# Early keys of a chunk: a VectorE copy of the scaled keys instead of a GpSimd product

## The chip, the cores and the metric
One Trainium2 chip, all eight cores. Each core computes one batch element of the layer, with the same program and its own data; the cores exchange nothing. The metric is the device time in microseconds (us) of the slowest core. TensorE, VectorE, ScalarE, GpSimd and SyncE are PE, DVE, ACT, POOL and SP in the rows; PEld is TensorE's weight load.

## What is computed
One hybrid decoder layer over 2048 tokens of width 1024. A combined projection feeds sliding-window attention and a gated linear recurrence (HGRN2: 4 heads, head width 128). Then follow the output projection, cross-attention to 256 memory tokens, a SwiGLU block and the final norm. The change lies in the recurrence, which the reference writes in chunks of 64 tokens:

```python
q, k, v, g = qc, kc, vc, gc                  # silu(q), 1 - f, i, log f
b = cumsum(g)
o_inter = (q * exp(b)) @ state
scores  = sum_d q[t,d] * k[s,d] * exp(b[t,d] - b[s,d])     # for s <= t
o_intra = scores @ v
state   = exp(b_last) * state + (k * exp(b_last - b)).T @ v
```

The kernel uses chunks of 128 tokens, measures `b` from the middle of the chunk, and so factors the scores into (q·exp(b)) times (k·exp(−b)): scaled queries QT and scaled keys KT, both bf16.

## The kernel before
The sequence is cut into 4 groups of 512 tokens. The mixing phase (to about 350 us) runs over 8 halves (`half(hi)`), each with two items `a = 2*hi` and `b = 2*hi + 1`; an item is one head of one group, four chunks of 128 tokens side by side in a tile of 128 × 512. The second part of an item's work (scores, output, state) is done in the next half, as items `c` and `d`. Cross-attention (to about 500 us) and the SwiGLU block follow; they use none of the tiles that the change touches.

Nothing is scheduled by a compiler: each engine has its own program (`pe_program`, `act_program`, `dve_program`, `pool_program`, `sp_program`) whose order is written out by hand. Engines wait for each other on semaphores that count the instructions of a kind (`Tally`), and each buffer notes who filled it and who gave it back (`Buf.take`, `fill`, `full`, `back`).

For an item i in a half:
- ScalarE writes the keys into TH (`hg_key`), later EN = exp(−b) and LG = exp(b) (`hg_exp`, L1085 and L1086).
- VectorE (`hg_gate`) writes KT = TH × EN (L1511, 128 × 512, bf16 from f32), QT = SQ × LG (L1517), and two small decays DEC (L1522, L1524). `gate(a)` is followed on VectorE by the work of slot 4 (an eviction, a rotary step or part of a norm); `gate(b)` is followed by part of a norm (`half_norm`, L1362, in halves other than 1 and 7) and by `swa_att`, which writes AT (L1550) and so gives PSUM bank 6 back to TensorE for the next attention product (L735). After that come mask products PT (L1540) and evictions (L1380 for the cross-attention weights of half 7).
- GpSimd (`hg_early`) writes KE, the first 64 columns of each chunk of the same product TH × EN (L1841, 128 × 256). TensorE (`hg_A`, L670) multiplies KE and a zero block with the first 64 query columns of a chunk, and the whole KT (L672) with the other 64. It does so in the next half.

On GpSimd the two products of a half stand ahead of the next half's first six weight loads (`load`, L1833, DMAs issued from GpSimd's queue), and the scaled states SGB (L1856) follow the loads. SyncE issues the loads of x and of the memory, and the copies of the rotary rows.

Of the kernel before, what the change touches and what calls it, by code (L numbers as in the profile page):

```python
# [9 lines left out]
ALU = mybir.AluOpType  # L10
# [45 lines left out]
class Tally:  # L56


    def __init__(self, nc, name, book, step=1):
        self.name = name  # L60
        self.sem = nc.alloc_semaphore(name)
        self.log = book.setdefault(name, {})
        self.n = 0
        self.step = step
# [207 lines left out]
def ring_units(hi):  # L272

    lst = []
    for s in range(10):
        for work in works(hi, s):
            if work[0] == "kv":
                lst += [("kv", 2 * work[1] + k) for k in range(2)]
            elif work[0] == "xa":
                lst += [("xq", work[1] + k) for k in range(2 if work[1] % 2 == 0 else 0)]  # L280
            elif work[0] != "hv":
                lst.append(work)
    return lst
# [42 lines left out]
class Plan:  # L326


    def __init__(self, nc, book):
        self.T = {}  # L330
        for name in (
            "none",
            "pe_sum", "pe_proj", "pe_att", "pe_hg",
            "act_sq", "act_r", "act_copy", "act_exp", "act_gate", "act_sin", "act_set",
            "dve_h", "dve_x", "dve_rope", "dve_ang", "dve_mask", "dve_mix", "dve_scan", "dve_state", "dve_copy", "dve_set",
            "dve_gate", "dve_sq", "pool_state", "pool_gate", "pool_sq",
        ):
            self.T[name] = Tally(nc, name, book)
        for name in ["in_prm", "in_cst", "in_pos", "in_mem", "out_y", "in_kr", "in_qr0", "in_qr1", "in_qr2", "in_qr3", "out_kv", "in_xk", "in_xv"] + ["in_x0%d" % c for c in range(8)] + ["in_x%s%d" % (s, k) for s in ("1", "0r", "2", "3s", "2r", "3") for k in range(2)]:
            self.T[name] = Tally(nc, name, book, 16)  # L340
        for i in range(NSLOT + 2):
            self.T["w%d" % i] = Tally(nc, "w%d" % i, book, 16)

        def bufs(name, n):
            return [Buf("%s%d" % (name, i), book, self.T) for i in range(n)]

        self.ps = bufs("ps", 8)
        self.w = bufs("w", NSLOT + 2)
        self.h1 = bufs("h1", 2)
        self.nq = bufs("nq", 4)  # L350
        self.xq, self.xt = bufs("xq", 2), bufs("xt", 2)
        self.nr = bufs("nr", 1)[0]
        self.th, self.sq, self.lg, self.en = bufs("th", 2), bufs("sq", 2), bufs("lg", 2), bufs("en", 2)
        self.ro, self.sg, self.fq = bufs("ro", 2), bufs("sg", 2), bufs("fq", 8)
        self.vr, self.qt, self.kt, self.kd = bufs("vr", 2), bufs("qt", 2), bufs("kt", 2), bufs("kd", 2)
        self.pt, self.e, self.qc = bufs("pt", 4), bufs("e", 2), bufs("qc", 1)[0]
        self.ke = bufs("ke", 2)
        self.at, self.ra, self.den = bufs("at", 2), bufs("ra", 1)[0], bufs("den", 1)[0]
        self.att, self.rec = bufs("att", 2), bufs("rec", 2)
        self.qa, self.ka, self.va = bufs("qa", 1)[0], bufs("ka", 2), bufs("va", 2)  # L360
        self.xe, self.xo, self.gs = bufs("xe", 4), bufs("xo", 2), bufs("gs", 2)
        self.bufs = (self.ps + self.w + self.h1 + self.nq + [self.nr] + self.th + self.sq + self.lg + self.en + self.ro + self.sg + self.fq
                     + self.vr + self.qt + self.kt + self.kd + self.ke + self.pt + self.e + [self.qc] + self.at + [self.ra, self.den]
                     + self.att + self.rec + [self.qa] + self.ka + self.va + self.xe + self.xo + self.gs + self.xq + self.xt)
        self.bank = {}
        self.turn = 0
# [609 lines left out]
def act_program(nc, M, P):  # L976
    act, T, PS = nc.scalar, P.T, P.ps
# [66 lines left out]
    def hg_tanh(i):  # L1044
        j, pb = i % 2, P.bank["hf", i]
        act.wait_ge(*PS[pb].full(("hf", i)))
        act.wait_ge(*P.th[j].take(i))
        act.wait_ge(*T["pool_gate"].at(i - 2))
        act.activation(out=M.TH[j][:, :], in_=M.PS[pb][:, :], func=AF.Tanh, scale=0.5).then_inc(*T["act_gate"].tick(("tanh", i)))
        PS[pb].back(("hf", i), T["act_gate"])  # L1050

# [71 lines left out]
    def att_sq(hp):  # L1123
        act.wait_ge(*P.at[hp % 2].full(hp))
        act.wait_ge(*P.en[1].take(("aq", hp)))
        act.wait_ge(*T["pool_gate"].at(2 * hp + 1))
        act.activation(out=M.AQ[:, :, :], in_=M.AT[hp % 2][:, :, :], func=AF.Square).then_inc(*T["act_sq"].tick())
        P.en[1].fill(("aq", hp), T["act_sq"])

# [223 lines left out]
def dve_program(nc, M, P):  # L1353
    dve, T, PS = nc.vector, P.T, P.ps
# [152 lines left out]
    def hg_gate(i):  # L1507
        j, t = i % 2, T["dve_gate"]
        dve.wait_ge(*T["act_gate"].at(("p", i)))
        dve.wait_ge(*P.kt[j].take(("kt", i), ("am", i - 2)))  # L1510
        dve.tensor_tensor(out=M.KT[j][:, :].rearrange("p (q t) -> p q t", q=4), in0=M.TH[j][:, :].rearrange("p (q t) -> p q t", q=4),  # L1511
                          in1=M.EN[j][:, :, 1:129], op=ALU.mult).then_inc(*t.tick())
        P.kt[j].fill(("kt", i), t)
        P.th[j].back(i, t)
        P.en[j].back(i, t)
        dve.wait_ge(*P.qt[j].take(("qt", i)))
        dve.tensor_tensor(out=M.QT[j][:, :].rearrange("p (q t) -> p q t", q=4), in0=M.SQ[j][:, :].rearrange("p (q t) -> p q t", q=4),  # L1517
                          in1=M.LG[j][:, :, 1:129], op=ALU.mult).then_inc(*t.tick())
        P.qt[j].fill(("qt", i), t)
        P.sq[j].back(i, t)  # L1520
        hd = i % 4
        dve.tensor_tensor(out=M.DEC[j][:, 1:4], in0=M.LG[j][:, 0:3, 128], in1=M.LG[j][:, 1:4, 0], op=ALU.mult).then_inc(*T["dve_state"].tick())  # L1522
        dve.wait_ge(*T["dve_state"].at((i - 4, "eb")))
        dve.tensor_tensor(out=M.DEC[j][:, 0:1], in0=M.EB[:, hd:hd + 1], in1=M.LG[j][:, 0, 0:1], op=ALU.mult).then_inc(*T["dve_state"].tick(("dec", i)))  # L1524
# [251 lines left out]
    for t, J in enumerate(THIRDS):  # L1776
        for k, (jj, g) in enumerate(FFN_ORDER[t]):
# [3 lines left out]
            if k == 0:  # L1781
                dve.wait_ge(*T["pe_proj"].at(("xs", NIT - 1, 1) if t == 0 else ("hid", t - 1, 7, 3)))
            dve.tensor_tensor(out=M.HID[:, jj, g * G:(g + 1) * G], in0=M.PS[pa + 1][:, :], in1=M.GS[pair % 2][:, :],  # L1783
                              op=ALU.mult).then_inc(*T["dve_mix"].tick(("hid", t, jj, g)))
# [40 lines left out]
def pool_program(nc, M, P):  # L1825
    pool, T = nc.gpsimd, P.T
# [6 lines left out]
        pool.dma_start(out=dst, in_=M.wu[unit_of(key), :, 0:n]).then_inc(*T["w%d" % s].tick())  # L1833
        P.w[s].fill(key, T["w%d" % s])

    def hg_early(i):

        j = i % 2
        pool.wait_ge(*T["act_gate"].at(("r", i)))
        pool.wait_ge(*P.ke[j].take(i))  # L1840
        pool.tensor_tensor(out=M.KE[j][:, 0:4, :], in0=M.TH[j][:, :].rearrange("p (q t) -> p q t", q=4)[:, :, 0:64], in1=M.EN[j][:, :, 1:65],  # L1841
                           op=ALU.mult).then_inc(*T["pool_gate"].tick(i))
        P.ke[j].fill(i, T["pool_gate"])

    def hg_states(i):
        t, j, g, hd = T["pool_state"], i % 2, i // 4, i % 4
        pool.wait_ge(*T["pe_hg"].at(("o", i - 2)))
        for c in range(0 if g > 0 else 1, 4):
            if c == 0:
                pool.wait_ge(*T["act_gate"].at(("p", i)))  # L1850
                pool.wait_ge(*T["dve_state"].at((i - 4, "eb")))
                src, left = M.SC[hd], M.EB[:, hd:hd + 1]
            else:
                pool.wait_ge(*T["dve_state"].at((i, c - 1)))
                src, left = M.ST[c - 1], M.LG[j][:, c - 1, 128:129]
            pool.tensor_scalar(out=M.SGB[j][:, c, :], in0=src[:, :], scalar1=left, scalar2=M.LG[j][:, c, 0:1],  # L1856
                               op0=ALU.mult, op1=ALU.mult).then_inc(*t.tick((i, c)))
        P.lg[j].back(i, t)
# [7 lines left out]
    def half(hi):  # L1866
        a, b, c, d = 2 * hi, 2 * hi + 1, 2 * hi - 2, 2 * hi - 1
        lst = ring_units(hi)
        if hi > 0:
            hg_early(c)  # L1870
            hg_early(d)
        for key in lst[0:6]:
            load(key)
        if hi > 0:
            hg_states(c)
            hg_states(d)
        for key in lst[6:8]:
            load(key)
        if hi == 1:
            mem_squares()  # L1880
        for key in lst[8:]:
            load(key)
# [6 lines left out]
        load(("hg", kind, hd))  # L1889
    for hi in range(NHALF):  # L1890
        half(hi)
    hg_early(14)
    hg_early(15)
    for m in range(4, 8):
        load(("wout", 2, m))
    for u in range(2):
# [17 lines left out]
def sp_program(nc, M, P):  # L1914
    sp, T = nc.sync, P.T
# [51 lines left out]
    for j in range(2):  # L1967
        sp.wait_ge(*P.th[j].take("xv", 14 + j))
    sp.wait_ge(*T["act_gate"].at(("ln", 15)))
    sp.wait_ge(*T["pool_gate"].at(15))  # L1970
    sp.dma_start(out=M.XVT[:, :, :].rearrange("p a b -> p (a b)"), in_=M.kvs[:, 2048:4096]).then_inc(*T["in_xv"].tick(0))
    sp.wait_ge(*T["pe_att"].at(("av", 15)))
    x_load("3", 3, 3, 1)
# [153 lines left out]
```

## Time and profile before

| what | value |
|---|---|
| median of 3 runs | 967.16 us (966.72 to 968.54) |
| the profiled execution | 966.74 us |
| span of its slowest core (core 3), first to last instruction | 965.4 us |
| spans of the other seven cores | 961.6 to 964.2 us |
| PE, DVE, ACT, POOL busy on core 3 | 918.0, 493.9, 422.8, 144.9 us |
| POOL products KE (L1841) | 16, 12.0 us together |

The profile is of one execution. What lies outside core 3's span is 966.74 − 965.4 = 1.3 us. A row of the timeline gives start, duration, engine, line and operation; in square brackets is how long the engine had been idle before it, and what released it. Equal neighbours are merged, with their count. The recorded duration of a VectorE operation overlaps the next one a little, so the distance from start to start is what it costs its engine.

### The profile page before, as it was taken

Reading aid. Unit: us, or ns where it says so; the run is one execution under the profiler, and the core shown is the slowest. Engines: PE = TensorE matmul, PEld = TensorE weight load, DVE = VectorE, ACT = ScalarE, POOL = GpSimd, SP = SyncE. Lnnn points to the kernel's source line nnn. Section 1 sums busy time; section 2 is a strip of 40 time slices with the busy share of each in tenths; the row PEclk is TensorE's granted clock in tenths of the full one; section 3 lists DMA queues with packets and bytes.
Section 4 is the critical chain, followed back from the end, with each engine's and each line's share of the span. In section 5 each row is a group of like instructions: output and inputs, shape, how many; then the busy total and the mean of one; then the engine's idle time right before and its main releaser. Section 6 shows DMA issues by size and latency. Waiting matters only on the chain.

```text
span 965.4 us, 16884 instructions; the slowest of 8 cores (961.6 to 965.4 us)
## 1 busy us (share of the span) xinstructions
PE 918.0 (95%) x5181; PEld 446.4 (46%) x5181; DVE 493.9 (51%) x896; ACT 422.8 (44%) x739; POOL 144.9 (15%) x261
## 2 busy tenths in 40 slices
PE   4997999999999899999999999999999999999995
PEld 1443565446445444444444444444444444444444
DVE  3368588587575776677773222442222342222377
ACT  3587977977878664554551111001111001111343
POOL 5033232332232331000020000000000000000000
PEclk9998999999999999999999999999999999999998
DMA  8994488553551894200255222222222221000036
GB/s 170 180 213 120 72 136 240 114 88 101 116 87 36 145 158 69 34 1 1 44 87 88 44 44 32 42 29 41 31 36 45 41 39 20 1 1 1 1 123 227
DMA packets 41555, 74.81 MB, mean 77 GB/s; under 512 B 3968, under 2 KB 9856, under 8 KB 41344
## 3 DMA queue, kind: packets, MB, share of 16 engines
q0 software_dynamic: 25488, 45.79, 30.6%
q1 hardware_dynamic: 15984, 27.96, 8.9%
q8 instruction: 47, 0.77, 0.3%
q14 instruction: 36, 0.29, 0.1%
HBM read 109.41 MB, written 9.44 MB: 123 GB/s over the span
## 4 chain that ended last, share of the span: by engine, by line
PE 85%; DVE 7%; issue 3%; ACT 3%; DMA 1%; SPq 1%; DVEq 0%; ACTq 0%
PE PS L952 31%; PE PS L527 15%; PE PS L469 13%; PE PS L832 5%; PE PS L617 5%; PE PS L922 4%; PE PS L486 3%; DVE H L1362 1%; PE PS L560 1%; PE PS L735 1%; DMA T<-pos 1%; DVE X L1812 1%; PE PS L717 1%; PE PS L436 1%; DVE PT L1540 1%
## 5 line engine op out<-in xcount | busy, mean ns | idle before, releaser
L952 PE MATMUL PS<-HTF,W 128*128 128x512 bf16 x1408 | 304.9, 379 | 0.7 <-DVE HTF L1362 0.7
L952 PEld LDWEIGHTS PS<-HTF,W 128*128 128x128 bf16 x1408 | 137.7, 98 | 167.2 <-issue 1.4
L1327 ACT ACTIVATE GS<-PS 128x512 f32<-128x512 f32 x88 | 52.5, 597 | 345.2 <-PE PS L952 345.2
L1783 DVE TENSOR_TENSOR HID<-PS,GS 128x512 bf16<-128x512 f32 x88 | 60.9, 692 | 230.3 <-PE PS L952 229.2
L1833 POOL DMA_DIRECT2D W<-wu x174 | 93.2, 573 | 539.8 <-PE PS L952 186.6
L469 PE MATMUL PS<-H,W 128*128 128x512 bf16 x576 | 138.7, 384 | 9.9 <-DVE T L1436 5.1
L527 PE MATMUL PS<-HID,W 128*128 128x512 bf16 x480 | 103.9, 379 | 0.0
L1449 DVE TENSOR_TENSOR X<-PS,X 128x512 f32<-128x512 f32 x96 | 65.9, 689 | 71.9 <-PE PS L527 59.2
L469 PEld LDWEIGHTS PS<-H,W 128*128 128x128 bf16 x576 | 53.5, 98 | 75.0 <-issue 21.7
L527 PEld LDWEIGHTS PS<-HID,W 128*128 128x128 bf16 x480 | 47.0, 98 | 56.6
L617 PE MATMUL PS<-XO,W 128*128 128x512 bf16 x256 | 59.8, 379 | 0.6 <-DVE XO L1709 0.6
L832 PE MATMUL PS<-H,W 128*128 128x512 bf16 x256 | 58.2, 379 | 1.2 <-DVE H L1362 1.2
L922 PE MATMUL PS<-HID,W 128*128 128x512 bf16 (+1 forms) x280 | 50.2, 336 | 0.7 <-DVE X L1803 0.6
L1362 DVE SCALAR_TENSOR_TENSOR H<-X,PRM,NR 128x512 bf16<-128x512 f32 x64 | 45.7, 764 | 3.9 <-ACT NR L985 3.6
L832 PEld LDWEIGHTS PS<-H,W 128*128 128x128 bf16 x256 | 24.9, 98 | 31.7 <-issue 2.3
L486 PE MATMUL PS<-W,H 128*128 128x128 bf16 x640 | 38.2, 219 | 1.2 <-DVE X L1458 1.2
L617 PEld LDWEIGHTS PS<-XO,W 128*128 128x128 bf16 x256 | 24.9, 98 | 30.0 <-issue 2.1
L486 PEld LDWEIGHTS PS<-W,H 128*128 128x128 bf16 x640 | 36.4, 98 | 4.1 <-issue 2.9
L922 PEld LDWEIGHTS PS<-HID,W 128*128 128x128 bf16 x280 | 27.0, 98 | 23.0 <-issue 1.3
L1108 ACT ACTIVATE E<-PS 128x512 bf16<-128x512 f32 x62 | 33.6, 596 | 7.2 <-PE PS L717 3.8
L1856 POOL TENSOR_SCALAR SGB<-ST,LG 128x128 bf16<-128x128 f32 x48 | 25.1, 522 | 76.7 <-DVE ST L1482 74.4
L1339 ACT ACTIVATE FQ<-X 128x512 bf16<-128x512 f32 (+1 forms) x40 | 21.2, 543 | 33.3 <-DVE X L1803 27.0
(151 smaller groups left out, 1063.7 us busy)
## 6 DMA issues: line engine op xcount, KB each, us to landing
W<-wu POOLq DMA_DIRECT2D x158, 256.0 KB, 5.6
X<-xT SPq DMA_DIRECT2D x12, 1024.0 KB, 11.8
yT<-X SPq DMA_DIRECT2D x6, 1024.0 KB, 4.2
W<-wu POOLq DMA_DIRECT2D x16, 224.0 KB, 3.4
X<-xT SPq DMA_DIRECT2D x8, 256.0 KB, 7.9
yT<-X SPq DMA_DIRECT2D x8, 256.0 KB, 2.2
T<-pos SPq DMA_DIRECT2D x4, 256.0 KB, 6.9
MEMX<-memT SPq DMA_DIRECT2D x1, 1024.0 KB, 37.4
```

The source lines that it names most:

```text
L469: mm = pe.matmul(M.PS[pb][:, :], lhsT=w[:, c * 128:(c + 1) * 128], rhs=h[:, c, :], start=c == 0, stop=c == 7)
L486: mm = pe.matmul(M.PS[pb][:, tt * 128:(tt + 1) * 128], lhsT=h[:, c, tt * 128:(tt + 1) * 128], rhs=w[:, c * 128:(c + 1) * 128], start=c == ...
L527: mm = pe.matmul(M.PS[pb][:, :], lhsT=w[:, c * 128:(c + 1) * 128], rhs=src(c), start=c == 0, stop=c == nk - 1)
L617: mm = pe.matmul(M.PS[pb][:, :], lhsT=M.W[:, BSLOT[c], m * 128:(m + 1) * 128], rhs=M.XO[g % 2][:, c, :], start=c == 0, stop=c == 7)
L832: mm = pe.matmul(M.PS[pb][:, :], lhsT=M.W[:, ASLOT[c], a0:a0 + 128], rhs=M.H1[g % 2][:, c, :], start=c == 0, stop=c == 7)
L922: mm = pe.matmul(M.PS[pb][:, 0:n], lhsT=w[:, c * 128:(c + 1) * 128], rhs=M.HID[:, c, g * G + t0:g * G + t0 + n], start=c == 0, stop=c == l ...
L952: mm = pe.matmul(M.PS[pb][:, :], lhsT=w[:, c * 128:(c + 1) * 128], rhs=M.HTF[g][:, c, :], start=c == 0, stop=c == 7)
L1327: act.activation(out=M.GS[pair % 2][:, :], in_=M.PS[pa][:, :], func=AF.Silu).then_inc(*T["act_gate"].tick())
L1362: dve.scalar_tensor_tensor(out=dst[:, c, 0:ncol], in0=src[:, c, 0:ncol], scalar=M.PRM[:, col:col + 1], in1=M.NR[:, 0:ncol], op0=ALU.mult, ...
L1449: dve.tensor_tensor(out=M.X[g][:, m, :], in0=M.PS[pb][:, :], in1=M.X[g][:, m, :], op=ALU.add).then_inc(*T["dve_x"].tick(key))
L1783: dve.tensor_tensor(out=M.HID[:, jj, g * G:(g + 1) * G], in0=M.PS[pa + 1][:, :], in1=M.GS[pair % 2][:, :], op=ALU.mult).then_inc(*T["dve_m ...
L1833: pool.dma_start(out=dst, in_=M.wu[unit_of(key), :, 0:n]).then_inc(*T["w%d" % s].tick())
```

## The change
`hg_early` and its sixteen products on GpSimd are removed, with the semaphore `pool_gate` and the three waits on it (in `hg_tanh`, in `att_sq`, and on SyncE ahead of the load of XVT). In `hg_gate` VectorE copies the first 64 columns of each chunk of KT into KE, after KT and QT and ahead of the decays.

```diff
 def hg_gate(i):            # VectorE
         dve.tensor_tensor(out=KT ..., in0=TH ..., in1=EN ..., op=ALU.mult)
-            .then_inc(*t.tick())
+            .then_inc(*t.tick(("kt", i)))
...
         P.sq[j].back(i, t)
+        dve.wait_ge(*t.at(("kt", i)))
+        dve.wait_ge(*P.ke[j].take(i))
+        dve.tensor_copy(out=M.KE[j][:, 0:4, :], in_=M.KT[j][:, :].rearrange("p (q t) -> p q t", q=4)[:, :, 0:64]).then_inc(*t.tick())
+        P.ke[j].fill(i, t)
         hd = i % 4
 
 def hg_tanh(i):            # ScalarE
-        act.wait_ge(*T["pool_gate"].at(i - 2))
 def att_sq(hp):            # ScalarE
-        act.wait_ge(*T["pool_gate"].at(2 * hp + 1))
 
 # GpSimd
-    def hg_early(i):
-        j = i % 2
-        pool.wait_ge(*T["act_gate"].at(("r", i)))
-        pool.wait_ge(*P.ke[j].take(i))
-        pool.tensor_tensor(out=M.KE[j][:, 0:4, :], in0=M.TH[j]...[:, :, 0:64], in1=M.EN[j][:, :, 1:65], op=ALU.mult)
-            .then_inc(*T["pool_gate"].tick(i))
-        P.ke[j].fill(i, T["pool_gate"])
 def half(hi):
-        if hi > 0:
-            hg_early(c)
-            hg_early(d)
         for key in lst[0:6]:
             load(key)
...
-    hg_early(14)
-    hg_early(15)
 
 # SyncE
-    sp.wait_ge(*T["pool_gate"].at(15))
     sp.dma_start(out=XVT ..., in_=kvs ...)
```

## Rows read from the trace of the kernel before

**Rows 1.** The page, busy time of each engine, its share and instructions
```profile
PE 918.0 (95%) x5181; PEld 446.4 (46%) x5181; DVE 493.9 (51%) x896; ACT 422.8 (44%) x739; POOL 144.9 (15%) x261
```

**Rows 2.** Waits of PE from 43 to 345 us: total, times, longest
```profile
PE PS L469 <- DVE T L1436: 5.1, 3, 3.3
```

**Rows 3.** Busy time by stretch, 88 to 92 us; the figure after POOL is the granted clock
```profile
88.00:92.00 4.00, 3.61 (x10) 0.97 (x8) 3.00 (x8) 0.98 (x2) 0.15 (x1) 0.50 0.03 8
```

**Rows 4.** Timeline of POOL, products KE: start, duration, what
```profile
48.89 1.14 POOL L1841 TENSOR_TENSOR KE<-TH,EN 128x256 bf16<-128x256 f32 x1 [11.38 <-ACT EN L1085]
50.89 0.91 POOL L1841 TENSOR_TENSOR KE<-TH,EN 128x256 bf16<-128x256 f32 x1 [0.86 <-ACT LG L1086]
...
135.92 1.33 POOL L1841 TENSOR_TENSOR KE<-TH,EN 128x256 bf16<-128x256 f32 x2
...
321.29 1.35 POOL L1841 TENSOR_TENSOR KE<-TH,EN 128x256 bf16<-128x256 f32 x2
```

**Rows 5.** Timeline of DVE, around those products and where POOL is idle
```profile
49.47 1.18 DVE L1540 TENSOR_TENSOR PT<-E,CB 128x512 bf16<-128x512 bf16 x2
...
51.17 1.17 DVE L1517 TENSOR_TENSOR QT<-SQ,LG 128x512 bf16<-128x512 f32 x1
...
52.41 0.74 DVE L1540 TENSOR_TENSOR PT<-E,CB 128x512 bf16<-128x512 bf16 x2
53.08 0.68 DVE L1511 TENSOR_TENSOR KT<-TH,EN 128x512 bf16<-128x512 f32 x1
53.68 0.68 DVE L1517 TENSOR_TENSOR QT<-SQ,LG 128x512 bf16<-128x512 f32 x1
...
135.07 2.75 DVE L1362 SCALAR_TENSOR_TENSOR H<-X,PRM,NR 128x512 bf16<-128x512 f32 x2
...
139.00 1.40 DVE L1362 SCALAR_TENSOR_TENSOR H<-X,PRM,NR 128x512 bf16<-128x512 f32 x2
...
205.45 1.18 DVE L1517 TENSOR_TENSOR QT<-SQ,LG 128x512 bf16<-128x512 f32 x1
...
320.94 2.27 DVE L1511 TENSOR_TENSOR KT<-TH,EN 128x512 bf16<-128x512 f32 x1
```

**Rows 6.** Timeline of PE, where it waited for what stands behind `gate`
```profile
55.36 0.93 PE L735 MATMUL PS<-PT,VA 128*64 128x512 bf16 x4 [1.12 <-DVE AT L1550]
...
138.66 0.94 PE L735 MATMUL PS<-PT,VA 128*64 128x512 bf16 x4 [1.22 <-DVE AT L1550]
...
213.49 1.03 PE L735 MATMUL PS<-PT,VA 128*64 128x512 bf16 x4 [1.05 <-DVE AT L1550]
...
323.76 0.60 PE L578 MATMUL PS<-W 128*128 128x256 bf16 x4 [0.37 <-ACT W L1161]
325.96 0.60 PE L578 MATMUL PS<-W 128*128 128x256 bf16 x4 [1.60 <-DVE W L1380]
```

**Rows 7.** Line L1406, a conversion of one SBUF tile: min/median/max ns, first to last start
```profile
L1406 DVE CAST T<-T x4: 419/419/426, 16.7 to 223.7; 128x512 f32<-128x512 int32 x4
```

**Rows 8.** Timeline of POOL, the weight loads at the start
```profile
11.67 11.94 POOL L1833 DMA_DIRECT2D W<-wu  x22 [9.43 <-DMA X<-xT]
```

**Rows 9.** Timeline of DVE, idle time behind a `gate`
```profile
91.71 0.69 DVE L1436 TENSOR_TENSOR T<-PS,COS 128x512 f32<-128x512 f32 x1 [1.00 <-ACT QC L1032]
...
319.27 0.69 DVE L1380 CAST W<-PS 128x512 bf16<-128x512 f32 x1 [0.18 <-PE PS L578]
320.26 0.76 DVE L1540 TENSOR_TENSOR PT<-E,CB 128x512 bf16<-128x512 bf16 x2 [0.30 <-PE PS L743]
```

**Rows 10.** Timeline of ACT, the reciprocal that AT needs in half 7
```profile
321.54 0.63 ACT L1120 ACTIVATE DEN<-DEN 128x512 f32<-128x512 f32 x1
```

**Rows 11.** Tile W from 50 to 60 us: loads issued, and time to landing
```profile
L1833 POOL DMA_DIRECT2D W<-wu x6: 535/562/593, 51.7 to 54.4; - x6
...
DMA to landing us min/median/max: 11.9/17.0/21.2
```

**Rows 12.** Tile W from 36 to 38 us: the one load before those
```profile
DMA to landing us min/median/max: 24.5/24.5/24.5
```

More of the change, by code:

```diff
@@ L335, in __init__ @@
             "dve_h", "dve_x", "dve_rope", "dve_ang", "dve_mask", "dve_mix", "dve_scan", "dve_state", "dve_copy", "dve_set",
-            "dve_gate", "dve_sq", "pool_state", "pool_gate", "pool_sq",
+            "dve_gate", "dve_sq", "pool_state", "pool_sq",
         ):
@@ L1511, in hg_gate @@
         dve.tensor_tensor(out=M.KT[j][:, :].rearrange("p (q t) -> p q t", q=4), in0=M.TH[j][:, :].rearrange("p (q t) -> p q t", q=4),
-                          in1=M.EN[j][:, :, 1:129], op=ALU.mult).then_inc(*t.tick())
+                          in1=M.EN[j][:, :, 1:129], op=ALU.mult).then_inc(*t.tick(("kt", i)))
         P.kt[j].fill(("kt", i), t)
@@ L1834, in load @@
         P.w[s].fill(key, T["w%d" % s])
-    def hg_early(i):
-        j = i % 2
-        pool.wait_ge(*T["act_gate"].at(("r", i)))
-        pool.wait_ge(*P.ke[j].take(i))
-        pool.tensor_tensor(out=M.KE[j][:, 0:4, :], in0=M.TH[j][:, :].rearrange("p (q t) -> p q t", q=4)[:, :, 0:64], in1=M.EN[j][:, :, 1:65],
-                           op=ALU.mult).then_inc(*T["pool_gate"].tick(i))
-        P.ke[j].fill(i, T["pool_gate"])
     def hg_states(i):
```

## Prediction
> **What bounds the kernel now.** I read the page first. TensorE is busy 95% of the span and GpSimd 15% [rows 1], so GpSimd's 12 us of products are not worth 12 us: an engine that is idle five sixths of the time sets nothing by its load. What a change in the recurrence can move is TensorE's idle time in the mixing phase, and that is read from the waits and from TensorE's timeline. The longest wait there is on a rotary step of VectorE, 3.3 us once in half 1 [rows 2]. It stands ahead of both `gate`s of its half, and the change does not touch it. The next ones stand behind `gate`: 1.12, 1.22 and 1.05 us for AT in halves 0, 2 and 4, and 1.60 us for an eviction of VectorE in half 7 [rows 6]. In each, VectorE runs a dense list in fixed order, `gate` included, and TensorE waits for something further down that list. So the question is whether the list ahead of these four points gets longer or shorter.
>
> It holds two things that pull against each other. The change adds a copy to each `gate`. And the trace shows that GpSimd's products lengthen VectorE's operations. I laid GpSimd's products beside VectorE's rows:
>
> - Half 0: the product at 48.89 us runs beside two mask products that take 1.18 us, against 0.74 for the same pair at 52.41; the one at 50.89 beside a QT of 1.17, against 0.68 at 53.68 [rows 4, 5]. Excess 0.44 + 0.49 = 0.93 us.
> - Half 2: two products at 135.92, 1.33 us together, lie inside a pair of norm operations that takes 2.75 us; the same pair alone takes 1.40 at 139.00 [rows 4, 5]. Excess 1.35 us, which is the products' own duration: the engines excluded each other.
> - Half 4: a QT of 1.18 [rows 5]. Excess 0.50 us.
> - Half 7: two products at 321.29, 1.35 us, beside a KT that takes 2.27 against 0.68 [rows 4, 5]. Excess 1.59 us.
>
> The excesses sum to 4.37 us, all ahead of a point for which TensorE waits. That GpSimd was the cause is inferred from the coincidence in time and size; a rival below takes it away.
>
> **What is removed.** The products go, and with them these 4.37 us. The waits on `pool_gate` in ScalarE and SyncE go too; I cost them at nothing, since TensorE's waits at the four points name VectorE [rows 6], and no row read names a wait on KE by ScalarE.
>
> **What is added: sixteen copies.** No row shows this copy (128 × 256, bf16, SBUF to SBUF, one source). Bounds come from two rows. KT, one f32 element a cycle and two sources, takes 0.68 us for 512 [rows 5]; a conversion of one SBUF tile takes 0.419 us for 512 [rows 7], as at two elements a step. The halved part is 0.26 us, so the fixed part is 0.419 − 0.26 = 0.16 us. A copy of 256 elements then is 0.16 + 0.13 = 0.29 us at the rate of the conversion, 0.42 at KT's rate, and 0.22 if it runs at twice the conversion's rate. From start to start an operation costs 0.08 less (KT 53.08, QT 53.68: 0.60 for a recorded 0.68 [rows 5]). So a copy costs c = 0.21 us, with 0.14 and 0.34 as ends. I take 0.21, because the conversion is the nearest row: one source, SBUF to SBUF. The copy's own wait on KT costs nothing, since a whole QT lies between. The wait on KE's buffer is for scores that TensorE made in the half's first part.
>
> The Trainium skill (VectorE: DVE Perf Modes, on the modes) says that a bf16 copy within SBUF can run in a 4× mode. By it the estimate is c = 0.14, and the sum below would be 3.4 us.
>
> What is queued behind the copy: the decays, then AT, the masks and evictions. Where VectorE idles soon after, the copy vanishes there: 1.00 us behind `gate(a)` in half 1, 0.18 + 0.30 us behind `gate(a)` in half 7 [rows 9]. In halves 3, 5 and 6 TensorE has no wait for AT, and I cost two copies there at nothing; the cover is the distance between AT's end and its use on TensorE, some tenths of a us, and two copies of more than about 0.3 each would show.
>
> **What moves: the weight loads.** GpSimd no longer stands still for EN ahead of six loads in each half, so these issue earlier. The largest move is in half 1: the product at 48.89 had been waited for over 11.38 us [rows 4], and the six loads behind it (51.7 to 54.4) could issue from about 38 us, ahead of or beside the loads of x. This would matter if they then took transfer time from x. But the load issued at 37 us landed 24.5 us later, at about 61.5 [rows 12], and the first of the six at 51.7 + 11.9 = 63.6 [rows 11]. They were queued behind it anyway, and I expect the same landings. In the other halves TensorE has no wait on a weight of these, and earlier costs nothing.
>
> **The sum.** At each point the gain is the excess less the copies ahead of it, capped by what else TensorE or VectorE waits for.
> - Half 0: 0.93 − 2c = 0.51 us, under the wait of 1.12.
> - Half 2: 1.35 − 2c = 0.93 us, under 1.22.
> - Half 4: 0.50 − 2c = 0.08 us.
> - Half 7: `gate(a)`'s copy vanishes, so 1.59 − c = 1.38 us, under 1.60. AT there would start at 322.5; its reciprocal is done at 321.54 + 0.63 = 322.17 [rows 10], and TensorE's first part of that pair (323.76 to 324.4) allows the second from 324.4, against 325.96 now [rows 6]: no other cap below 1.38.
>
> Total 2.90 us. The profiled execution would go from 966.74 (965.4 of span and 1.3 around it) to 963.84. It lay 0.4 us under the median of 967.16, so I forecast 967.16 − 2.90 = 964.3 us. What comes after is bound by TensorE itself, so the gain is kept. In general the sum is 4.37 − 7c: 3.4 us at c = 0.14, 2.0 at c = 0.34, nothing at c = 0.62.
>
> **Rivals.**
> - *Part of the gain is taken back.* One step, most likely the large one of half 7, meets a wait that I missed (ScalarE's evictions, a landing), or the clock takes some. After the 3.3 us wait of half 1 the granted clock is 0.50 for a stretch (1.2 instead of 2.4 GHz) [rows 3]; if a shift makes that stretch a microsecond or two longer on the slowest core, half of this is lost. Price 1 to 1.7 us, time 965.3 to 966.
> - *The products were not the cause.* If the long operations stay long without them, only copies are added: two in each of halves 0, 2, 4 and one in half 7, 7c = 1.5 us, 968.6. Against it: four coincidences, one of them equal to the product's duration.
> - *The work is hidden anyway* and neither side shows: 967. Against it: VectorE's list is dense up to the points of rows 6.
> - *Slower: the copy has to wait for GpSimd.* If a one-source copy within SBUF is excluded by whatever GpSimd does, a weight load's issue included, it costs 0.21 plus up to the 0.54 us that one issue takes (11.94 us for 22) [rows 8], c = 0.75; the sum at the four points is 4.37 − 5.25 = −0.9 us, and two copies of 0.75 pass the cover of halves 3, 5 and 6 by about 1 us each: −3.9 in all, 971.1. Its place is `gate` beside the loads that now issue freely, and it decides from c = 0.62. Against it: the conversions of L1406 at 16.7 us ran while GpSimd issued 22 loads from 11.67 to 23.6, and none took over 0.426 us against a least of 0.419 [rows 7, 8].
>
> The Trainium skill (SBUF — State Buffer, on the two sides of SBUF) calls the pair of ports that VectorE and GpSimd share an exclusive lock, held for a whole instruction by a VectorE operation in a two-port mode or a GpSimd operation. Rows 4 and 5 agree for two-source operations beside a reading product. The same rule speaks against the change, since it lets the new copy block or be blocked by a load's descriptors; that is the fourth rival's mechanism, and rows 7 and 8 do not show it for a conversion.
>
> **How the numbers follow.** Forecast with c between its ends, 963.8 to 965.2: 0.62. Part taken back, 965.2 to 966.5: 0.18. Products not the cause: 0.05. Hidden: 0.06. Copy waits for GpSimd: 0.07. Faster than 963.8 (the low clock's stretch shorter on the slowest core): 0.02. A measurement of this kernel can tell about 0.2% (1.9 us) from no change, so faster means below 965.2, slower above 969.1. Faster has the forecast and the last case, 0.64; same the second, third and fourth, 0.29; slower the fifth, 0.07. The range goes from 962.3, for the low clock at both sides of the sum's upper end, to 967.0, which takes in the second rival and most of the hidden case, and leaves out about 0.15.
>
> **What would show it.** In the trace of the changed kernel: VectorE's KT, QT and L1362 pairs all at 0.68, 0.68 and 1.40 us; the copy at about 0.29 us, 0.21 from start to start; TensorE's wait for AT in half 2 down from 1.22 to about 0.3 and the one in half 7 from 1.60 to about 0.2; AT in half 0 about 0.5 us earlier against the half's start; six weight loads issued near 38 us but landing from 63 us on. The prediction fails if the long operations stay, if a copy takes over 0.6 us, or if TensorE shows a wait in halves 3, 5 or 6 that was not there.

## The result and the profile after

The changed kernel is slower: 970.21 us (median of 6 runs, 969.19 to 970.69) against 966.51 (6 runs, 964.61 to 968.54) for the kernel before, a ratio of 1.0036 [1.0025, 1.0046]. By the ratio that is +3.5 us (the medians differ by 3.7), where −2.90 was forecast. All times here and below are of fast executions; a few ran in a slower state of the chip, with one die at a lower clock, and are left out. The profiled execution took 970.66 us; its slowest core is core 1 (969.6 us), whose span was 962.4 us before. Rows of after are of core 1, rows of before of core 3 where nothing else is said.

The page, busy time of each engine; it answers to [rows 1]:
```profile
PE 918.8 (95%) x5181; PEld 447.2 (46%) x5181; DVE 492.9 (51%) x912; ACT 422.7 (44%) x739; POOL 131.4 (14%) x245
```
GpSimd is busy 13.5 us less. VectorE has 16 instructions more, but is busy 1 us less. So the change did to the engines what it says, and the loss must be sought in TensorE's idle time and its clock.

First the part that came out as forecast. By line, VectorE, after (busy, mean ns of one, idle ahead):
```profile
L1515 DVE TENSOR_TENSOR QT<-SQ,LG 128x512 bf16<-128x512 f32 x16 | 10.9, 684 | 0.0
L1509 DVE TENSOR_TENSOR KT<-TH,EN 128x512 bf16<-128x512 f32 x16 | 10.9, 683 | 0.0
```
and before, core 1 too:
```profile
L1511 DVE TENSOR_TENSOR KT<-TH,EN 128x512 bf16<-128x512 f32 x16 | 12.5, 780 | 0.0
L1517 DVE TENSOR_TENSOR QT<-SQ,LG 128x512 bf16<-128x512 f32 x16 | 12.4, 772 | 0.0
```
All sixteen of each now take the undisturbed time of [rows 5], 0.68 us. The copy, all sixteen, and one of them beside its neighbours on VectorE's timeline (start, duration):
```profile
L1521 DVE COPY KE<-KT x16: 214/219/221, 51.7 to 322.6; 128x256 bf16<-128x256 bf16 x16
```
```profile
92.64 0.22 DVE L1521 COPY KE<-KT 128x256 bf16<-128x256 bf16 x1
92.77 0.15 DVE L1524 TENSOR_TENSOR DEC<-LG 128x3 f32<-128x3 f32 x1
```
It is recorded at 0.22 us and costs its engine 92.77 − 92.64 = 0.13 us, not 0.21. TensorE's timeline at the points of [rows 6], halves 0, 2, 4 and 7, after:
```profile
51.87 0.86 PE L717 MATMUL PS<-QA,KA 64*128 64x512 bf16 x2 [0.54 <-ACT E L1107]
...
55.15 0.93 PE L735 MATMUL PS<-PT,VA 128*64 128x512 bf16 x4 [0.53 <-DVE AT L1552]
...
136.76 0.38 PE L701 MATMUL PS<-KD,CB 128*128 128x512 bf16 x1 [0.27 <-ACT RA L982]
...
139.26 0.94 PE L735 MATMUL PS<-PT,VA 128*64 128x512 bf16 x4
...
213.60 0.94 PE L735 MATMUL PS<-PT,VA 128*64 128x512 bf16 x4 [0.82 <-DVE AT L1552]
...
324.97 0.60 PE L578 MATMUL PS<-W 128*128 128x256 bf16 x4 [0.15 <-DVE W L1378]
```
In half 2 before, the short wait for ScalarE was there too:
```profile
135.09 0.38 PE L701 MATMUL PS<-KD,CB 128*128 128x512 bf16 x1 [0.26 <-ACT RA L982]
```
The waits of 1.12, 1.22, 1.05 and 1.60 us are now 0.53, none, 0.82 and 0.15. To see what TensorE gained at each point, take the distance between two of its starts around it. Half 2: from the start at 135.09 to the one at 138.66 it was 3.57 us, and from 136.76 to 139.26 it is 2.50, a gain of 1.07. Half 4 gives 0.23 and half 7 gives 1.45, as their waits do. In half 0 two other waits changed as well. The one for the mask product PT fell from 0.79 to 0.34, and a new one of 0.54 for ScalarE took that back; the distance over all three (47.19 to 55.36 before, 47.58 to 55.15 after) shrank by 0.60. Together TensorE gained 3.35 us.

Now what it cost. The longest waits of TensorE from 43 to 345 us, core 1 (total, times, longest), after:
```profile
PE PS L469 <- DVE T L1434: 7.0, 3, 5.1
PE PS L527 <- DMA W<-wu: 4.5, 1, 4.5
```
The first answers to [rows 2], where it was 5.1 in all and 3.3 once. The second was absent on core 1 before.

**Loss 1, half 1.** VectorE's and GpSimd's timelines, after, core 1:
```profile
80.58 0.42 DVE L1531 TENSOR_REDUCE LG<-LG 128x4 f32<-128x256 f32 x1
81.10 1.23 DVE L1533 TENSOR_TENSOR_SCAN LG<-RST,LG 128x516 f32<-128x516 bf16 x1
82.25 0.40 DVE L1531 TENSOR_REDUCE LG<-LG 128x4 f32<-128x256 f32 x1
82.75 4.72 DVE L1533 TENSOR_TENSOR_SCAN LG<-RST,LG 128x516 f32<-128x516 bf16 x1
```
```profile
82.34 4.03 POOL L1856 TENSOR_TENSOR MQ<-MEMX 128x512 bf16<-128x512 f32 x4
```
The same stretch of the kernel before, core 3:
```profile
80.28 0.41 DVE L1529 TENSOR_REDUCE LG<-LG 128x4 f32<-128x256 f32 x1
81.16 1.23 DVE L1531 TENSOR_TENSOR_SCAN LG<-RST,LG 128x516 f32<-128x516 bf16 x1 [0.47 <-DVE LG L1529]
82.31 0.39 DVE L1529 TENSOR_REDUCE LG<-LG 128x4 f32<-128x256 f32 x1
82.81 1.51 DVE L1531 TENSOR_TENSOR_SCAN LG<-RST,LG 128x516 f32<-128x516 bf16 x1
```
```profile
82.04 5.47 POOL L1863 TENSOR_TENSOR MQ<-MEMX 128x512 bf16<-128x512 f32 x4
```
The second scan (`hg_scan`, the running sum of the log gates) meets the four squares of the memory, MQ, on GpSimd (`mem_squares`), which the change doesn't touch. Before, it started 0.77 us behind MQ's first product and took 1.51 us, so it can have stood behind one product at most, and GpSimd paid (5.47 us instead of 4.03). After, it started 0.41 us behind and took 4.72 us: it got through only once all four were done (82.34 + 4.03 = 86.37, plus 1.1 us for the scan itself is 87.47, its end). It starts earlier against MQ because VectorE no longer pauses 0.47 us ahead of the first scan. TensorE waits for VectorE's rotary step behind it, 5.13 us instead of 3.27, and 5.13 or 5.14 instead of 3.19 to 3.27 over all cores:
```profile
89.53 3.57 PE L469 MATMUL PS<-H,W 128*128 128x512 bf16 x8 [5.13 <-DVE T L1434]
```
Its clock falls during the wait, here at about 86.7 us, when TensorE had been idle for 2.3 us. Busy time by stretch, after, core 1 (the figure after POOL's is the granted clock):
```profile
88.00:92.00 4.00, 2.47 (x6) 0.87 (x7) 3.83 (x9) 1.08 (x2) 0.00 (x0) 0.50 0.31 53
```
The rows on both sides of [rows 3], before, core 3:
```profile
84.00:88.00 4.00, 0.73 (x4) 0.29 (x3) 3.83 (x7) 2.47 (x5) 4.00 (x4) 0.81 0.14 26
92.00:95.50 3.50, 3.50 (x18) 1.29 (x18) 3.25 (x7) 3.00 (x9) 1.76 (x3) 0.81 0.26 26
```
The stretch at half speed now lasts 6.8 us on five cores and 3.4 us on three. Before, it lasted 6.8 us on core 3, the slowest, 3.4 us on six cores, and core 2 had none. So on the slowest core it is as long as it was, 6.8 us; the mean of the eight went from 3.4 to 5.5 us.

**Loss 2, half 7.** TensorE's timeline, core 1:
```profile
332.58 1.87 PE L527 MATMUL PS<-ATT,W 128*128 128x512 bf16 x4 [4.50 <-DMA W<-wu]
```
This is a wait for weights, 3.1 to 4.6 us on seven cores (on cores 2 and 4 it stands at L578, a product for the cross-attention weights, on the others here, at the output projection). Before, TensorE waited for no weight longer than 0.95 us in this half. The four matmuls then take 1.87 us instead of 1.03, since the clock has fallen:
```profile
332.50:336.00 3.50, 3.42 (x9) 1.28 (x10) 0.00 (x0) 0.00 (x0) 0.00 (x0) 0.52 1.03 196
```
Such a stretch (3.4 or 6.8 us) now stands in half 7 on all eight cores; before, on core 6 alone. The weights come with three loads issued by GpSimd; SyncE's load of XVT (512 KB) follows. After, issues and time to landing:
```profile
L1835 POOL DMA_DIRECT2D W<-wu x3: 527/532/535, 320.2 to 321.5; - x3
...
DMA to landing us min/median/max: 4.9/5.9/10.9
```
```profile
322.20 0.34 SPq L1958 DMA_DIRECT2D XVT<-kvs  x1
```
Before, core 3:
```profile
L1833 POOL DMA_DIRECT2D W<-wu x3: 532/537/547, 319.7 to 320.7; - x3
...
DMA to landing us min/median/max: 4.9/5.6/6.3
```
```profile
323.39 0.34 SPq L1971 DMA_DIRECT2D XVT<-kvs  x1
```
XVT shares memory with TH, so its load waits for the last KT to have read TH. KT took 2.27 us beside GpSimd's products [rows 5] and takes 0.68 now; so the load follows the first of the three by 322.20 − 320.16 = 2.04 us instead of 323.39 − 319.71 = 3.68, and the slowest of them lands after 10.9 us instead of 6.3. TensorE was ready for it at 328.08 us, 6.6 us after the third was issued, so a landing of 6.3 would have been in time. Over all eight cores the slowest of the three took 5.1 to 7.7 us before and takes 8.7 to 11.4 now.

### The profile page after: what moved, and what is told of

It reads as the page before. It is cut to its first block, busy times and chain, and to the rows that moved or that the text cites. A ratio compares the mean times of both kernels' runs of the same rounds, so it can differ in the third digit from the quotient of the medians.

```text
span 969.6 us, 16859 instructions; the slowest of 8 cores (964.6 to 969.6 us)
## 1 busy us (share of the span) xinstructions
PE 918.8 (95%) x5181; PEld 447.2 (46%) x5181; DVE 492.9 (51%) x912; ACT 422.7 (44%) x739; POOL 131.4 (14%) x245
## 4 chain that ended last, share of the span: by engine, by line
PE 85%; DMA 5%; DVE 5%; issue 3%; ACT 2%; SPq 1%; DVEq 0%; POOL 0%; ACTq 0%; POOLq 0%
PE PS L952 31%; PE PS L527 15%; PE PS L469 12%; PE PS L832 6%; PE PS L617 5%; PE PS L922 4%; DMA X<-xT 3%; PE PS L486 3%; DVE H L1360 1%; DMA W<-wu 1%; PE PS L560 1%; DMA T<-pos 1%; DVE X L1814 1%; PE PS L717 1%; PE PS L735 1%
## 5 line engine op out<-in xcount | busy, mean ns | idle before, releaser
L527 PE MATMUL PS<-ATT,W 128*128 128x512 bf16 x128 | 33.7, 387 | 5.8 <-DMA W<-wu 4.5
```

The lines of the kernel that those rows point to most:

```text
L527: mm = pe.matmul(M.PS[pb][:, :], lhsT=w[:, c * 128:(c + 1) * 128], rhs=src(c), start=c == 0, stop=c == nk - 1)
```

## The experiments

The theory: the gain is there, and two side effects of moving work by a microsecond or two outweigh it, one in half 1 (a scan behind MQ), one in half 7 (XVT's load beside weight loads). The rivals: the copies are the cost; or the earlier weight loads of every half are. Ratios are to the kernel before, run on the same chip; its own median was 966.7 in the sets of e1 to e12 and 967.1 in that of e13 and e14.

| run | median us | ratio |
|---|---|---|
| after | 970.21 | 1.0036 [1.0025, 1.0046] |
| e6, no copies | 970.80 | 1.0037 [1.0024, 1.0049] |
| e2, MQ held | 967.71 | 1.0010 [1.0001, 1.0019] |
| e1, XVT held until the weights landed | 969.17 | 1.0023 [1.0012, 1.0035] |
| e11, XVT 1.4 us later | 967.78 | 1.0007 [0.9997, 1.0017] |
| e3, MQ and XVT held | 966.45 | 0.9994 [0.9985, 1.0003] |
| e8, MQ, XVT and the last load of x held | 963.30 | 0.9961 [0.9948, 0.9975] |
| e4, kernel before, MQ held | 966.68 | 1.0002 [0.9993, 1.0011] |
| e12, kernel before, the three of e8 | 966.68 | 0.9997 [0.9988, 1.0006] |
| e13, kernel before, four memsets more | 969.69 | 1.0026 [1.0017, 1.0036] |
| e14, after, first scan 0.5 us later | 968.98 | 1.0017 [1.0007, 1.0026] |

**e6: no copies.** The changed kernel without its sixteen copies; KE is zero, so the early-key scores of each chunk are left out of its output.
```diff
-        dve.tensor_copy(out=M.KE[j][:, 0:4, :], in_=M.KT[j]...[:, :, 0:64]).then_inc(*t.tick())
...
-        dve.memset(M.KE[j][:, 4, :], 0.0)...
+        dve.memset(M.KE[j][:, :, :], 0.0)...
```


> The changed kernel without its sixteen copies: the early keys are left at zero, so the scores of the first 64 queries of each chunk are not computed rightly; nothing else is left out. Theory: the copies themselves cost almost nothing, since both losses come from removing the products; the scan of half 1 and the weight wait of half 7 stay, 969 to 970. Rival: the copies are what slowed the kernel, and the time falls to 964 to 966.

Without them it is as slow as with them, and both losses stand (scan 4.72 us, wait for T 5.14, waits for weights of 2.2 to 4.4 us in half 7). The copies are not the cost; the rest of the change is enough for both losses: the products gone and two waits more in each `gate` of VectorE's program.

**e2: MQ held until both scans are done.** The changed kernel with one wait on GpSimd.
```diff
 def mem_squares():         # GpSimd
         pool.wait_ge(*T["in_mem"].at(0))
+        pool.wait_ge(*T["dve_scan"].at(("b", 3)))
```


> The changed kernel, but GpSimd starts the four products MQ of half 1 only after VectorE's second scan of that half. Theory: the second scan takes 4.72 us because it starts while the first MQ runs and is shut out until all four are done; behind the scan it takes 1.23 us, TensorE's wait of 5.13 us falls to below 3.3 us (the value of the kernel before), and the time falls by 2 to 5 us, to 965 to 968. Rival: the scan is long for another reason (the removed waits, fetching of code), and then it and the time stay (970).

Scan and products, core 1:
```profile
79.49 1.23 DVE L1533 TENSOR_TENSOR_SCAN LG<-RST,LG 128x516 f32<-128x516 bf16 x1
```
```profile
80.88 4.39 POOL L1857 TENSOR_TENSOR MQ<-MEMX 128x512 bf16<-128x512 f32 x4 [1.82 <-DVE LG L1533]
```
The wait for T falls from 5.13 to 2.99 us and the time by 2.5 us, the size of loss 1: 2.1 us of wait, and the stretch at half speed is back to what it was before, 6.8 us on one core and 3.4 on six. Waits for weights of 2.1 to 4.4 us stay in half 7 on six cores.

**e4: the same wait in the kernel before.**

> The kernel before with one edit, MQ behind the second scan of half 1. Theory: there the scan slipped in between two of GpSimd's products (1.51 us against 1.23), so little is to be had: TensorE's wait of 3.27 us falls to about 3.0 and the time by 0 to 0.5 us, to 966 to 966.5. Rival: MQ costs the kernel before as much as the changed one, and it gains 2 us or more.

The ratio is 1.0002: the kernel before had next to nothing to win there, its scan losing only 0.28 us (1.51 against 1.23). TensorE's wait for T did not fall to 3.0 as expected but rose from 3.27 to 3.37 us: with MQ later, the two mask products behind the scan take 2.09 us beside it, instead of 1.73. So the 2.5 us of e2 are a loss of the change given back, not an improvement that any version would show.

**e1: XVT's load held until the weights have landed.** The changed kernel with one wait on SyncE.
```diff
+    sp.wait_ge(*P.w[slot_of(("wout", 2, 3))].full(("wout", 2, 3)))
     sp.dma_start(out=M.XVT..., in_=M.kvs[:, 2048:4096])
```


> The changed kernel, but SyncE issues the load of XVT only after the weights of wout(2,3) have landed. Theory: in half 7 the earlier end of KT releases this load about 1.6 us earlier against TensorE, so that it shares the transfer engines with the three weight loads issued just before it; held back, the third of them lands 7 to 8 us after the first is issued instead of 9.5 to 12, TensorE's wait for it falls from 3 to 4.5 us to under 1, the half-speed stretch behind that wait goes, and the time falls from 970.2 to about 966. Rival: the weights are late because VectorE's copy keeps GpSimd from writing descriptors, or because the loads issue too late for an earlier TensorE whatever XVT does; then the wait stays at 3 us or more and the time at about 970.

SyncE's timeline, and the three weight loads, core 1:
```profile
324.79 0.34 SPq L1959 DMA_DIRECT2D XVT<-kvs  x1
325.23 0.38 SPq L1906 DMA_DIRECT2D X<-xT  x1
```
```profile
L1835 POOL DMA_DIRECT2D W<-wu x3: 527/532/535, 317.6 to 318.9; - x3
...
DMA to landing us min/median/max: 3.5/4.7/5.8
```
The loads land in time again and the wait of 4.5 us is gone on core 1 and at most 1.3 us on any core. But only 1.0 us of time comes back, where 4 were expected, and the interval overlaps that of after: XVT and the 1 MB of x now issue together, and the next weights are late instead (waits of 0.7 to 2.8 us between 335 and 342 us, with a half-speed stretch of 3.4 us behind them on five cores).

**e11: XVT's load a little later.** The changed kernel; the load waits for AT of half 7 instead, so that it stands 3.48 us behind the first weight load (322.18 against 318.70), near the 3.68 of before.
```diff
+    sp.wait_ge(*T["dve_mix"].at(("at", 14)))
     sp.dma_start(out=M.XVT..., in_=M.kvs[:, 2048:4096])
```


> The changed kernel with one edit: SyncE issues the load of XVT after AT of half 7 instead of after KT, about 1.6 us later, which is where it stood against the weight loads in the kernel before. Theory: a shift of this size decides, since in the kernel before XVT's first packets moved just when the third weight load ended; TensorE's wait for that load falls from 3 to 4.5 us to under 1.5, later waits stay as small as before, and the time falls to 966 to 968. Rival: only a XVT well out of the way helps; the wait stays above 3 us, the time at 970.

```profile
L1835 POOL DMA_DIRECT2D W<-wu x3: 527/532/535, 318.7 to 320.0; - x3
...
DMA to landing us min/median/max: 5.2/5.7/7.5
```
The slowest of the three lands after 7.5 us (5.6 to 8.2 over the eight cores, about as before), no wait for weights in half 7 is over 1.3 us, no core has a half-speed stretch there, and the time falls by 2.4 us although loss 1 is still in it (wait for T 5.13). With e1 this makes a row: XVT 2.04, 3.48, 3.68 and 7.19 us behind the first load, the slowest landing 10.9, 7.5, 6.3 and 5.8.

**e3: MQ and XVT held (e2 with e1).**

> The changed kernel with both edits, XVT behind the weights of wout(2,3) and MQ behind the second scan. Theory: the two losses are independent and are all that was lost, so the sum appears: about 970.2 - 4 - 3 = 963, which is below the kernel before (966.5) by the 2 to 3 us that the removed products were worth at the four points, and by what the scan gains. Rival: something else that the change brings, the copies for instance, costs the rest, and the time stays at or above 966.

966.45 us, 3.8 less than after and level with before, where 963 was expected: the two losses are not all, or their cures cost something. On core 1 the next weight loads still land late beside XVT and x:
```profile
L1835 POOL DMA_DIRECT2D W<-wu x3: 532/547/557, 327.4 to 328.4; - x3
...
DMA to landing us min/median/max: 10.9/12.5/14.2
```

**e8: and the last load of x held until the weights of the cross-attention have landed.** The changed kernel with the two waits of e3 and one more.
```diff
     sp.wait_ge(*T["pe_att"].at(("av", 15)))
+    sp.wait_ge(*P.w[slot_of(("xo", 3))].full(("xo", 3)))
     x_load("3", 3, 3, 1)
```


> The changed kernel with MQ behind the scan, XVT behind the weights of wout(2,3), and the last half of x (1 MB) behind the weights of the cross-attention output. Theory: with XVT moved back the end of the mixing phase is bound by transfers (TensorE still waited 1.7 to 3.7 us for the weights of wout(2,6) and wout(2,7) near 340 us), and the 1 MB of x, not needed before 365 us, takes their share; moved back, these waits fall below 1 us and the time to 963 to 964.5. Rival: that stretch is bound by the weight loads themselves, which start only when TensorE gives back their slots; then the waits stay and the time is 966.

The same weight loads, and SyncE, core 1:
```profile
L1835 POOL DMA_DIRECT2D W<-wu x3: 532/548/557, 323.5 to 324.5; - x3
...
DMA to landing us min/median/max: 5.9/7.6/8.6
```
```profile
319.73 0.34 SPq L1960 DMA_DIRECT2D XVT<-kvs  x1
340.50 0.38 SPq L1907 DMA_DIRECT2D X<-xT  x1
```
963.30 us, faster than both kernels. Waits for weights of 0.9 to 2.8 us remain between 333 and 337 us on three cores, where all were expected under 1 us, so it isn't at its end.

**e12: the three waits of e8 in the kernel before.**

> The kernel before with the same three edits. Theory: nothing is to be repaired there, so it gains little: MQ behind the scan about 0.3 us, the loads under 1 us, 965.5 to 966.5; the distance to the changed kernel with the same edits is then what the removed products are worth without side effects, 2 to 3 us. Rival: the edits help both kernels alike (963.5 to 964), and the change itself is worth nothing.

966.68 us, no different from the kernel before. So e8's gain isn't that of its waits: between e8 and e12 only the change differs, and it is worth 966.68 − 963.30 = 3.4 us. The traces show most of it: TensorE's waits from 43 to 345 us add up to 15.8 us per core in e8 and 18.9 in e12 (mean of the eight), 3.1 less. The rival of the earlier weight loads falls with this, since e8 has them all.

**Why the scan moved.** The 0.47 us pause ahead of the first scan stands at the same instruction on every core of before and in e4 and e12, which share its VectorE program. It is absent in e6, whose VectorE program has the changed kernel's waits and no copies, and in after and the other kernels with its program (e1, e2, e3, e8 and e11), where a pause of 0.46 us stands at a rotary-table product near 150 us and another near 220 us. That looked like a property of the place in the program, not of the work. Two runs tell.

**e13: four small memsets more, at the start of VectorE's program of the kernel before.**
```diff
+    for k in range(4):
+        dve.memset(M.EB[:, k:k + 1], 0.0).then_inc(*T["dve_set"].tick("zero"))
     dve.memset(M.RST[:, :, 1], -1.0).then_inc(*T["dve_set"].tick("rst"))
```


> The kernel before with four more small memsets (128x1) among VectorE's first instructions; nothing else. In the kernel before VectorE pauses 0.47 us ahead of one scan of half 1, with nothing to wait for, at the same instruction in every core and in both experiments that share its VectorE program; the kernels with another VectorE program do not pause there, and those with the copies pause 0.46 us at an unrelated rotary-table product (150.2 us). Theory A: the pause belongs to the position of the instruction in VectorE's program. Then four more instructions ahead of it move it away, the second scan starts some 0.4 us after GpSimd's products MQ instead of 0.8 and takes about 4.7 us, TensorE's wait for T goes from 3.3 to 5.1 us, and the time is 967.2 + 1.8 + some clock, 968.5 to 970.5, without any of the change in it. Theory B: the pause came from GpSimd's products of KE or the waits on them. Then nothing changes: scan 1.5, wait 3.3, 967 us.

VectorE and GpSimd, core 1:
```profile
81.03 1.23 DVE L1531 TENSOR_TENSOR_SCAN LG<-RST,LG 128x516 f32<-128x516 bf16 x1
...
82.68 5.35 DVE L1531 TENSOR_TENSOR_SCAN LG<-RST,LG 128x516 f32<-128x516 bf16 x1
```
```profile
82.27 4.03 POOL L1865 TENSOR_TENSOR MQ<-MEMX 128x512 bf16<-128x512 f32 x4
86.27 0.67 POOL L1843 TENSOR_TENSOR KE<-TH,EN 128x256 bf16<-128x256 f32 x1
```
The pause is gone on all cores and the scan, 0.41 us behind MQ, loses to everything that GpSimd has in a row: its end at 88.03 is 1.1 us after the end of KE at 86.94. TensorE's wait is 5.8 us and the time 0.26% longer, though none of the change is in it. Expected were 4.7 and 5.1 us; KE's product, which the changed kernel doesn't have, is the difference.

**e14: the changed kernel, its first reduction of half 1 done twice.**
```diff
 def hg_scan(i):            # VectorE
+        if i == 2:
+            dve.wait_ge(*T["dve_scan"].at(("mid", i)))
+            dve.tensor_reduce(out=M.LG[j][:, :, 0], in_=M.LG[j][:, :, 1:65], ...).then_inc(...)
         dve.wait_ge(*T["dve_scan"].at(("mid", i)))
```


> The changed kernel with the first reduction of half 1 done twice (item 2, one more VectorE operation of 0.40 us, 0.5 from start to start), ahead of the first scan; the same numbers come out. Theory A (the offset between the second scan and GpSimd's products decides): the second scan starts about 0.9 us behind MQ, takes 1.5 us again instead of 4.72, TensorE's wait for T goes from 5.13 back to about 3.3 to 3.5 us, and the time from 970.2 to about 968, although VectorE does more. Theory B (the scan loses to MQ however they lie, or the missing products of KE are at fault): 4.7 us stays, and 0.5 us is added to the wait, 970.7.

```profile
80.67 1.51 DVE L1536 TENSOR_TENSOR_SCAN LG<-RST,LG 128x516 f32<-128x516 bf16 x1
```
```profile
79.73 5.63 POOL L1859 TENSOR_TENSOR MQ<-MEMX 128x512 bf16<-128x512 f32 x4
```
With 0.5 us more work on VectorE the scan takes 1.51 us again, 0.94 behind MQ, and the wait for T is 3.43. The time is 1.2 us under that of after (1.8 by the ratios), taken from two sets of runs whose intervals just touch. On that the trace is firmer than the time: loss 2 stands in it in full (waits of 2.9 to 4.8 us), and it hides what the rest of loss 1 would give.

## Why the prediction was wrong

**The cause of the long operations, right.** All of KT, QT and the norm operations that lay beside KE products are back at 0.68, 0.68 and 0.74 us; the rival in which the products were not the cause falls.

**The copy, right in kind, too dear in size.** It costs 0.13 us from start to start against c = 0.21, just under the lower end of 0.14. The fourth rival (the copy waits for GpSimd) falls: all sixteen took 214 to 221 ns. In e6 they cost nothing that shows. The conversion of [rows 7] was the wrong neighbour. The Trainium skill (VectorE: DVE Perf Modes, The perf-mode tier table) gives a bf16 copy within SBUF the 4× mode; the estimate from it was 0.14, and by that rule the trace agrees.

**The four gains, right.** 0.51, 0.93, 0.08 and 1.38 us were forecast; TensorE gained 0.60, 1.07, 0.23 and 1.45. With the measured c = 0.13 the same sums give 0.67, 1.09, 0.24 and 1.46, in all 4.37 − 7c = 3.5 us against 3.35. One wait of the same size was left out of the list, 1.24 us for VectorE's X near 312 us; it is 1.24 us after the change too. That e8 against e12 gives 3.4 us of time agrees with this, but is in part luck: 0.4 us of it is half 1's wait for T (3.0 against 3.4 us), since e12 has the pause ahead of its first scan and e8 hasn't, and the clock's share isn't known.

**The cover, right.** No wait for AT appeared in halves 3, 5 and 6. The loads that now issue from 37.4 us on took 25.3 to 32.2 us, so none landed before 62.7 us, much as [rows 11, 12] had it.

**The step that failed first: half 1's wait "stands ahead of both `gate`s of its half, and the change does not touch it".** The change puts nothing ahead of it in half 1, but shifts VectorE's program by the instructions of half 0's two gates, and that took away a pause of 0.47 us. Nothing in the list of work before the wait got longer by the change's own doing; an operation of 1.23 us came to lie where GpSimd shuts it out. The rows to have asked were beside [rows 5]: the scan at 1.51 us against 1.23 elsewhere, under MQ at 5.47. That is the same signature (a long operation beside GpSimd's products) that was priced at four other points, and here with four products in a row behind it: the exposure was up to 3.2 us more, for whatever shifts the scan by 0.4 us. It cost 2.5 us (e2 against after). e13 brings the same loss into the kernel before by taking away the pause alone, and e14 takes the long scan out of the changed kernel by a delay alone.

**The step that failed second: "no other cap below 1.38" for half 7, and "the gain is kept".** SyncE's load of XVT is released by KT. The text took the removed wait on `pool_gate` ahead of it as free, and so it is; but it did not ask what the shorter KT releases. The load came 1.64 us closer to the weight loads ahead of it, and TensorE waited 4.50 us for a weight for which it had not waited before: more than half 7 gained. A later load alone (e11) gives back 2.4 us.

**The clock** was named as a rival's price of 1 to 1.7 us. The half-speed stretch of half 1 grew on most cores, and a new one came in half 7 on all of them; the waits of 3.1 to 5.1 us with which it came were not foreseen. Its share of the loss is large. Mean of the eight cores in the two profiled executions: TensorE's waits from 43 to 345 us went from 18.9 to 20.6 us, only 1.7 more, since the gains at the four points stand against the two losses; the time at half speed went from 12.2 to 18.4 us over the whole execution. An estimate from that: 6.2 us more at half speed cost up to 3.1 us of TensorE's work. 1.7 and 3.1 make up to 4.8 us, and the spans grew by 4.3. Undoing one loss returns 2.5 us (e2) or 2.4 (e11), undoing both 3.8 (e3), and e8, which also moves x's load away, 6.9. In e8 the waits are 4.8 us shorter than after, and the time at half speed 6.7 us.

The slower case had a chance of 0.07, with a copy that waits for GpSimd as its only mechanism. The chance that a shift of a dense schedule meets an overlap elsewhere should have been the larger one.

## What to carry over

When an edit makes an operation shorter, follow each semaphore that it gives, DMA issues above all: a transfer released a microsecond or two earlier can land on top of the one that TensorE needs next. And list every place where one engine's operation is already stretched by another's, also outside the code that changes: each is a cliff that a shift of 0.4 us can fall off, and a wait that keeps the two apart fixes it (e2) and cost nothing measurable where it wasn't needed (e4). To measure what a change is worth, put the same such waits into both versions (e8 against e12).

## What the runs showed of the hardware

- A scan of VectorE that starts 0.41 us behind the first of several back-to-back two-source products of GpSimd got its turn only after the last: 4.72 us behind four, 5.35 behind five. At 0.77 to 0.94 us behind the first, it took 1.51 and GpSimd paid (5.47 to 5.63 us for four instead of 4.03). The Trainium skill (SBUF — State Buffer, SBUF: two separate sides) says that of a VectorE operation with two inputs in SBUF and a GpSimd operation that reads SBUF the one that starts first has the shared ports for its whole duration, and the other is blocked. The exclusion agrees. But at 0.41 us the scan also lost to three products that came after it was due, so the order of the starts alone doesn't decide here. Between 0.41 and 0.77 us nothing was measured.
- VectorE pauses 0.46 to 0.48 us at a fixed place of its program, with nothing to wait for, the same place on every core; four memsets at the start of the program (e13) took it away and cost the kernel before 0.26%, through the scan that then came 0.41 us behind GpSimd. What happens in the pause no row shows.
- A 512 KB load of SyncE issued 2.04 us behind the first of three 256 KB loads of GpSimd, instead of 3.68, came with a slowest landing of 10.9 us instead of 6.3 (8.7 to 11.4 instead of 5.1 to 7.7 over the eight cores). The Trainium skill (DMA: Bandwidth & Descriptors, Queues, rings and completion order) has each DMA engine take turns between its queues packet by packet, so that a later load on another queue doesn't stand behind the earlier ones; by that rule the trace agrees, though it shows landings and not packets.
- In TensorE's waits of 3.27 us (before, core 3) and of 5.13 and 4.50 us (after, core 1) the granted clock fell to 0.50 (1.2 instead of 2.4 GHz) after TensorE had been idle for 2.4, 2.3 and 4.4 us, and it stayed there for 6.8, 6.8 and 3.4 us; four matmuls that take 1.03 us took 1.87. No stretch followed a wait of 3.19 us on core 2 of before, so a wait of this length doesn't always bring one.
